# Prefix state as (tokens x weighted keys) x value weights, gate rows between key blocks, output gate around it in plain f32

### Which function is being tuned?

```python
def mlstm_layer(x, g_norm, w_in, b_gates, g_out, w_out, c0, n0, m0):
    proj = rmsnorm(x, g_norm) @ w_in
    q, k, v, o, gates = ...                     # columns of proj; 8 heads, DK = 64, DV = 128
    li, lf = ...                                # log input and log forget gates, from softcap(gates + b_gates)
    h, c, n, m = mlstm_scan(q, k, v, li, lf, c0, n0, m0)
    h = h * lax.rsqrt(jnp.mean(h * h, axis=-1, keepdims=True) + NORM_EPS)
    h = h.reshape(B, T, D_MODEL) * g_out * jax.nn.sigmoid(o)
    return h @ w_out, c, n, m

# in mlstm_scan, per chunk of tokens
        num = jnp.einsum('bhts,bhsv->bhtv', s, vc) + w_inter[..., None] * jnp.einsum('bhtd,bhdv->bhtv', qc, c)
        den = jnp.sum(s, axis=-1) + w_inter * jnp.einsum('bhtd,bhd->bht', qc, n)
        h = num / jnp.maximum(jnp.abs(den), jnp.exp(-m_t))[..., None]
        c_new = decay[..., None, None] * c + jnp.einsum('bhsd,bhsv->bhdv', kc * w_in[..., None], vc)
        n_new = decay[..., None] * n + jnp.einsum('bhsd,bhs->bhd', kc, w_in)
```

### Which lines change?

The prefix values are no longer computed. With X the prefix tokens, K their weighted keys and W the value weights, the prefix state K^T (X W) is computed as (X^T K)^T W: eight products u of 128 input dimensions by 512 key columns over three chunks, each split again into high and low parts and multiplied with the value weights, 256 columns at a time, while those are there for the own tokens' values. The normaliser gets its own narrow product. The tokens and the weighted keys are split into high and low parts for it. The gate rows run between the key blocks, the rows' transposes between the query blocks; all of the output gate is plain f32, six of its blocks before the values and two behind them. The warm-up has 24 transposes.

```diff
-WARM = 15
+WARM = 24
...
-        return ([("wk", g) for g in range(4)] + [("wq", g) for g in range(4)] + [("wv", c, g) for c, g in BY_COLUMN]
-                + [("wo", c, g) for c, g in BY_COLUMN] + [("out", c, g) for c, g in OUT_ORDER] + ffn)
+        return ([("wk", g) for g in range(4)] + [("wq", g) for g in range(4)] + [("wo", 0, g) for g in range(4)]
+                + [("wo", 1, g) for g in range(2)] + [("wv", c, g) for g in range(4) for c in range(2)]
+                + [("wo", 1, g) for g in range(2, 4)] + [("out", c, g) for c, g in OUT_ORDER] + ffn)
...
-    return name[0] in ("v", "va") or name[:2] == ("wo", 1) or name in SEAMS
+    return name[0] in ("v", "va", "wo") or name in SEAMS
...
@@ TensorE @@
+                def gates(ks):
+
+                    parts = [(0, w * P, lambda i, k: xp[:, i, k, 0:w * P])] if w else []
+                    for k in ks:
+                        x_own(k)
+                        for at, width, part in parts + [(1, P, lambda i, k: xh[0][:, i, k, :])]:
+                            out = gates_out[at]
+                            mm(out[0:2 * G_N, 0:width], gsp[:, k, :], part(0, k), start=(k == 0), stop=False)
+                            ins = mm(out[0:G_N, 0:width], gsp[:, k, 0:G_N], part(1, k), start=False, stop=(k == KT - 1))
...
+                for g in range(4):
+                    if g == 2:
+                        gates_out = {i: take(USE[r, "gates", i]) for i in range(0 if w else 1, 2)}
+                        pe.wait_ge(g_split, n + 1)
+                        gates(range(4))
+                    elif g == 3:
+                        gates(range(4, KT))
+                    split_block(b0 + g, 2 * g, 2, HALF, [(outs[t], *chunk(t)) for t in range(w + 1)],
+                                x_last if g == 3 else x_before, x_own)
...
+                output_gate(0, b0 + 8, range(4), take(USE[r, "o", 0]), {1: keys_turned, 2: queries_turned})
...
+                def product(m, out, t):
+
+                    x_hi, x_lo = xt_hi(t)[:, cut(m, P)], xt_low[:, t, cut(m, P)]
+                    hi, lo = kw[:, t, 0, :], kw[:, t, 1, :]
+                    mm(out, x_hi, hi, start=(t == 0), stop=False)
+                    mm(out, x_hi, lo, start=False, stop=False)
+                    ins = mm(out, x_lo, hi, start=False, stop=(t == w - 1))
...
-                        split_block(b0 + 8 + 4 * c + g, 2 * g, 2, HALF, [(outs[t], *chunk(t)) for t in range(w + 1)])
...
-                    for i in range(PAIRS if w else 0):
-                        out = take(USE[r, "st", i])
-                        for t in range(w):
-                            ins = mm(out[:, 0:2 * VW], ktok[:, t, cut(i, P)],
-                                     vtok[:, t, 2 * i:2 * i + 2, :].rearrange("p e c -> p (e c)"), start=(t == 0),
-                                     stop=(t == w - 1))
...
+                        us = [take(USE[r, "u", m]) for m in range(4)]
+                        for t in range(w):
+                            pe.wait_ge(xt_split, chunks + t + 1)
+                            pe.wait_ge(kw_split, chunks + t + 1)
+                            for m in range(4):
+                                product(m, us[m], t)
+
+                        out = take(USE[r, "n"])
+                        for i in range(PAIRS):
+                            for t in range(w):
+                                ins = mm(out[:, i:i + 1], ktok[:, t, cut(i, P)], irst[:, t:t + 1], start=(t == 0), stop=(t == w - 1))
...
+                                mm(sts[c], zero[:, :], kw[:, 0, 0, :], start=True, stop=False)
...
+                            mm(vs[c], xh[0][:, 0, k, :], hi, start=(k == 0), stop=False)
+                            mm(vs[c], xh[0][:, 0, k, :], lo, start=False, stop=False)
+                            ins = mm(vs[c], xh[0][:, 1, k, :], hi, start=False, stop=(k == KT - 1))
...
+                            pe.wait_ge(u_split, made + 2 * g + 2)
+                            for k in (2 * g, 2 * g + 1):
+                                for i in range(2):
+                                    part, last = slice(2 * i * P, 2 * (i + 1) * P), i == 1 and k == KT - 1
+                                    at = slice(k % 2 * HALF + part.start, k % 2 * HALF + part.stop)
+                                    u_hi, u_lo = (uh[:, k % 4, h, cut(2 * c + i, P)] for h in range(2))
+                                    mm(sts[c][:, part], u_hi, whi[:, s, at], start=False, stop=False)
+                                    mm(sts[c][:, part], u_hi, wlo[:, s, at], start=False, stop=False)
+                                    ins = mm(sts[c][:, part], u_lo, whi[:, s, at], start=False, stop=last)
...
+                output_gate(1, b0 + 22, range(2, 4), gate_out, {})
...
@@ ScalarE @@
+                for t in range(w):
+                    a(xt_hi(t), xtok[:, t, :], ACT.Copy).then_inc(xt_high, 1)
...
+                for t in range(w):
+                    act.wait_ge(kw_ready, chunks_before(r) + t + 1)
+                    a(kw[:, t, 0, :], ktok[:, t, :], ACT.Copy).then_inc(kw_high, 1)
...
+                        a(uh[:, m % 4, 0, :], bank(u), ACT.Copy, scale=par[:, C_MIXA + m:C_MIXA + m + 1]).then_inc(u_high, 1)
...
@@ VectorE @@
+                    v.tensor_tensor(xt_low[:, t, :], xtok[:, t, :], fb(xt_hi(t)), ALU.subtract).then_inc(xt_split, 1)
...
+                    v.tensor_tensor(kw[:, t, 1, :], ktok[:, t, :], fb(kw[:, t, 0, :]), ALU.subtract).then_inc(kw_split, 1)
...
+                        ins = v.scalar_tensor_tensor(out=uh[:, m % 4, 1, :], in0=bank(u), scalar=par[:, C_MIXA + m:C_MIXA + m + 1],
+                                                     in1=fb(uh[:, m % 4, 0, :]), op0=ALU.mult, op1=ALU.subtract)
```

More of the change, by code:

```diff
@@ L250, in plan @@
             order.add("xs", (r, "h"), 2)
-            for t in range(w + 1):
-                new("kc", t, full=False)
-            goes_on(3)
+            keys = tuple(new("kc", t, full=False) for t in range(w + 1))
+            goes_on(2)
+            if w:
+                new("gates", 0, full=False)
+            new("gates", 1, full=False)
+            goes_on()
+            if w:
+                filled("gates", 0)
+            filled("gates", 1)
+            new("gt")
             for t in range(w):
@@ L256, in plan @@
             ends("kc", w)
-            new("gates")
             new("qc", full=False)
+            goes_on(2)
+            held = keys
+            new("rows", 0), new("rows", 1)
+            held = ()
             goes_on()
-            new("gt")
-            goes_on(2)
             ends("qc")
-            new("rows", 0), new("rows", 1)
-            held = tuple(new("vc", 0, t, full=False) for t in range(w + 1))
+            new("o", 0, full=False)
+            goes_on()
+            new("kTm")
             goes_on()
@@ L267, in plan @@
             goes_on()
-            new("kTm")
-            goes_on()
+            ends("o", 0)
             new("cols")
-            for t in range(w):
[L272 to L276, removed]
-            goes_on(2)
[L278 to L291, removed]
+            gate = new("o", 1, full=False)
+            held = (gate,)
+            goes_on(2)
+            for g in range(4):
+                if w and g % 2 == 0:
+                    for m in range(4):
+                        new("u", 2 * g + m)
+                    if g == 0:
+                        new("n")
+                for c in range(2):
+                    if g == 0:
+                        held += (new("vc", c, full=False),)
+                        if w:
+                            held += (new("st", c, full=False),)
+                    if g < 3:
+                        goes_on()
+                        continue
+                    if c == 1:
+                        new("s", 0), new("s", 1)
+                    if w:
+                        filled("vc", c)
+                    ends("st" if w else "vc", c)
+                if g == 1:
+                    new("qwT")
+            held = (gate,)
             for i in range(PAIRS):
                 new("num", i)
-            held = (new("o", 1, full=False),)
-            goes_on(2)
-            new("hT", 0)
             goes_on()
@@ L299, in plan @@
             held = ()
+            new("hT", 0)
             if r == 0:
@@ L611, in cut, with xt_hi, products_before @@
             return slice(h * width, (h + 1) * width)
+        def xt_hi(t):
+            return xt_first[:, :] if t == 0 else xt_rest[:, t - 1, :]
+        def products_before(r):
+            return KT * sum(w > 0 for k, w in RUNS[:r] if k == "A")
         def col(name, w, t=0):
@@ L856, in run_a, with x_last @@
                 outs = [take(USE[r, "kc", t]) for t in range(w + 1)]
[L857 to L872, removed]
+                def gates(ks):
[6 more added lines that the diff above has]
+                            ins = mm(out[0:G_N, 0:width], gsp[:, k, 0:G_N], part(1, k), start=False, stop=(k == KT - 1))
```

(182 more changed lines are left out.)

250 lines of the change are left out of this document (137 added, 113 removed).

### What does the profiler show before the change?

One profiled execution on the slowest core, in us unless ns is written; L12 is line 12 of the kernel. 1 busy time (PEld: TensorE's weight loads), 2 busy tenths in 40 slices (PEclk: granted clock), 3 DMA queues, 4 the chain that ended last, 5 costly groups with the idle time before them and its releaser, 6 DMA issues.

```text
span 412.7 us, 5843 instructions; the slowest of 8 cores (409.4 to 412.7 us)
## 1 busy us (share of the span) xinstructions
PE 397.9 (96%) x2159; PEld 323.1 (78%) x2159; DVE 261.4 (63%) x399; ACT 252.5 (61%) x389; POOL 43.3 (10%) x70
## 2 busy tenths in 40 slices
PE   7998999999999999999999999999999999999991
PEld 6786787878667799898898765767769989899980
DVE  3626762416468687767655867676787776765482
ACT  4678534453876767766557755585657766656461
POOL 2540014000032001110101000001000110101200
PEclk9999999999999999999999999999999999999996
DMA  7999997331289999999999999999999999999201
GB/s 224 291 336 341 333 308 263 104 102 52 66 241 279 301 339 348 333 331 310 342 337 337 312 337 348 299 333 338 249 303 321 295 325 331 334 328 330 105 6 57
DMA packets 31606, 112.17 MB, mean 272 GB/s; under 512 B 3880, under 2 KB 3912, under 8 KB 31568
## 3 DMA queue, kind: packets, MB, share of 16 engines
q1 hardware_dynamic: 29808, 107.23, 80.5%
q0 software_dynamic: 1472, 4.18, 3.8%
q10 hardware_dynamic: 288, 0.29, 0.2%
HBM read 109.80 MB, written 1.89 MB: 271 GB/s over the span
## 4 chain that ended last, share of the span: by engine, by line
PE 83%; DVE 6%; DMA 5%; ACT 2%; SPq 2%; issue 1%; ACTq 0%; DVEq 0%
PE banks L802 19%; PE banks L729 11%; PE banks L730 11%; PE banks L731 11%; PE banks L742 8%; DMA xtok<-in_tok 5%; PE banks L837 5%; PE banks L835 5%; PE banks L836 5%; DVE wlo L608 4%; PE banks L748 3%; PE banks L944 1%; ACT whi L1200 1%; PE banks L1120 1%; PE banks L1023 1%; PE banks L1130 1%
## 5 line engine op out<-in xcount | busy, mean ns | idle before, releaser
L608 DVE TENSOR_TENSOR wlo<-wraw,whi 128x1024 fp32r<-128x1024 f32 x131 | 158.4, 1237 | 84.7 <-ACT whi L1200 83.6
L1200 ACT ACTIVATE whi<-wraw 128x1024 fp32r<-128x1024 f32 x131 | 134.6, 1052 | 48.8 <-PE banks L731 32.0
L802 PE MATMUL banks<-xf,wraw 128*128 128x128 f32 x704 | 82.2, 275 | 0.0
L802 PEld LDWEIGHTS banks<-xf,wraw 128*128 128x128 f32 x704 | 80.9, 192 | 0.7
L729 PE MATMUL banks<-whi,xh 128*128 128x512 f32 (+1 forms) x184 | 74.6, 405 | 0.3 <-DVE wlo L608 0.2
L730 PE MATMUL banks<-wlo,xh 128*128 128x512 f32 (+1 forms) x184 | 70.8, 385 | 0.0
L731 PE MATMUL banks<-whi,xh 128*128 128x512 f32 (+1 forms) x184 | 70.8, 385 | 0.0
L729 PEld LDWEIGHTS banks<-whi,xh 128*128 128x128 f32 x184 | 34.6, 188 | 10.1 <-issue 2.9
L730 PEld LDWEIGHTS banks<-wlo,xh 128*128 128x128 f32 x184 | 34.7, 189 | 7.8 <-issue 1.3
L731 PEld LDWEIGHTS banks<-whi,xh 128*128 128x128 f32 x184 | 34.6, 188 | 7.4
L742 PE MATMUL banks<-wraw,xf 128*128 128x512 f32 x80 | 37.1, 596 | 0.1
(11 more groups left out here) (246 smaller groups left out, 410.2 us busy)
## 6 DMA issues: line engine op xcount, KB each, us to landing
wraw<-in_a SPq DMA_DIRECT2D x44, 512.0 KB, 11.2
wraw<-in_v SPq DMA_DIRECT2D x44, 512.0 KB, 12.4
wraw<-in_d SPq DMA_DIRECT2D x32, 512.0 KB, 11.2
wraw<-in_e SPq DMA_DIRECT2D x12, 512.0 KB, 12.9
wraw<-in_wv SPq DMA_DIRECT2D x8, 512.0 KB, 20.2
wraw<-in_wo SPq DMA_DIRECT2D x8, 512.0 KB, 18.4
wraw<-in_out SPq DMA_DIRECT2D x8, 512.0 KB, 13.0
wraw<-in_ka SPq DMA_DIRECT2D x8, 512.0 KB, 12.8
```

Of the source, the lines that this page charges most:

```text
L608: ve.tensor_tensor(wlo[:, s, :], wraw[:, b % NRAW, :], fb(whi[:, s, :]), ALU.subtract).then_inc(w_split, 1)
L802: ins = mm(out["v"][:, cut(i, P)], wraw[:, b % NRAW, cut(k, P)], xf[:, k, :], start=(k == 0), stop=(k == KT - 1))
L1200: a(whi[:, s % NSP, :], wraw[:, c % NRAW, :], ACT.Copy).then_inc(w_high, 1)
```

### How long did it take before?

| | before |
|---|---|
| median of 3 runs | 413.75 us (413.54 to 414.19) |
| the profiled execution | 414.47 us |
| its span on the slowest core | 412.7 us |
| TensorE busy | 397.9 us (96%) |
| VectorE busy | 261.4 us (63%) |
| ScalarE busy | 252.5 us (61%) |
| GpSimd busy | 43.3 us (10%) |
| granted TensorE clock, mean of that core | 0.992 |
| DMA | 112.17 MB, mean 272 GB/s |

### Faster or slower?

The kernel now needs 1.1% more time.

The changed kernel takes 418.12 us (median of 4 runs, 417.9 to 418.73), the kernel before beside it 413.81 us (413.54 to 414.19). The ratio is 1.0106, with a 95% interval of 1.0088 to 1.0123: slower by 4.3 us, where 409.0 us was forecast. The slowest core of the profile spans 416.2 us, against 412.7 us.

A forecast was written before the change was run, and what follows sets the result against it. TensorE's work, corrected for waits, was taken to set the time where the change acts. Terms were summed as -7.5 + 1.6 + 1 - 1 + 1.5 = -4.4 us, perhaps 5, giving 409.0 us, range 406.0 to 412.3 us.

The forecast's parts named there:

- The saving in products: TensorE's products at the change: 38.5 us removed, 30 to 32 us added in their place, so 7 to 8 us less.
- The output gate in plain f32, the gate rows between the key blocks: Output gate's first half in plain f32: 1.6 us more; wait ahead of the gate transposes falls away: 1 us gained.
- 0.5 us at the end: End of the stage: 0.5 us of new waits, as the state's second half is added just ahead of its use.
- The named way to a slower kernel: VectorE and ScalarE fall behind at both product groups, TensorE stands 8 us or more: 417 us; chance of slower 0.11.
- New waits in the middle: New TensorE waits: 0.5 us in the key blocks' end and 0.5 to 1 us at the products.
- After the stage nothing changes: Behind the changed stage nothing changes, so the gain, 4.4 us, perhaps 5, should stay.
- loads that run 16 blocks ahead: After the stage: loads are issued 16 blocks ahead of use, the reason given why the gain should stay; no size given.
- The warm-up, 1 us: Kernel start: warm-up grows from 15 to 24 transposes, pushing the start back by about 1 us.

### Why was the prediction wrong?

**The saving in products: right.** The forecast was 7 to 8 us less of products. 72 products of 512 columns and 96 of 256, 0.23 and 0.12 us apart, are 16.6 and 11.3 us, the narrow ones 2.6 us and the two zero products 0.5 us: 31 us for the 38.5 us that went, so 7.5 us less.

**The output gate in plain f32, the gate rows between the key blocks: right.** The 1.19 us wait ahead of the gate transposes is gone, and two plain blocks still take 3.5 us.

**The end of the stage, "0.5 us at the end": the step that failed, and the main cause.** The forecast allowed 0.5 us of waits at the end of the stage and looked there only for the state's second half. It didn't ask from which PSUM bank the transposes of the gated numerators would now be served. Banks are given out in turn, and one that is still held is passed over. The change takes the transposes' bank after the gate's second half is finished and no longer passes over the gate's bank, so the transposes are given that very bank and wait until ScalarE has emptied it with the tanh: their source is there at 112.06 us, they start at 115.78 us. Behind this 3.89 us wait the granted clock is 0.50 from 116 to 120 us, and the next 3.9 us of work take 6.8 us. With nothing altered but the bank, the ratio to the kernel before fell from 1.0106 to 0.9989, 4.8 us (give or take 1.3 us, as the two ratios are from two chips), which is the whole slowdown. (0.23 and 1.26 us of waits remain there, 1 us more than forecast.) With the bank still shared and the wait filled with 17 idle products, the ratio was 1.0040: some 2.7 us of the 4.8 us are the clock, the rest is the wait.

The bank is not the whole miss. With it put right the kernel is at 0.9989 x 413.8 = 413.3 us, still 4.3 us above the forecast of 409.0 us and a little above the end of its range, 412.3 us. What is known of that part stands in the paragraphs below.

**The named way to a slower kernel, TensorE standing 8 us or more for VectorE and ScalarE at the products, 417 us: not what happened.** The time came out near that figure by another mechanism, the bank. At the products TensorE waited 1.23 us.

**New waits in the middle, 1 to 1.5 us: too low.** They came to 1.03 + 0.71 us at two query blocks and 1.23 us at the second key chunk, 3.0 us, where the kernel before had 0.8 us of such waits, so 2.2 us were new. The first two are weight splits that VectorE does among the rows of the gates, the third the order on VectorE: with the second key chunk's low part moved ahead the wait went from 1.23 to 0.36 us, and the time didn't change measurably.

**The clock: not in the sum.** All prices were taken at the upper level. Besides the drop at 116 us there is one behind the normaliser's narrow products, at 70 us, on two of the eight cores of the changed kernel, the slowest among them, where it costs 1.5 us. With 3 of 12 narrow products left, no core had it; that was one profile, on another chip, so the cause of this drop is likely and not shown.

**The terms together.** On the slowest cores the second half's transposes start 4.3 us later in the changed kernel (122.61 and 118.31 us). Read from the timelines, the start gives +0.7 us, the products -7.5, the plain gate blocks +1.6, the gate wait that fell away -1.2, the new waits +2.2, the clock at 70 us +1.5, the wait for the bank +3.9 and the slowed work behind it +2.9: 4.1 us, so nearly all of the 4.3 us is accounted for.

**"After the stage nothing changes": right for the changed kernel, open for its gain.** The 4.3 us that the slowest core has lost at 122.61 us are 4.3 us still at the second query transposes (274.71 and 270.44 us). With the bank put right the second half's transposes start at 115.9 to 117.4 us on the eight cores, against 116.2 to 118.7 us before, on another chip, so the slowest core is 1.3 us ahead there; at the end 0.5 us is to be seen (ratio 0.9989, 0.9963 to 1.0015), and the uncertainty takes in both 1.3 us and nothing. On four cores a new wait of 1.5 to 2.1 us stands in the attention's query stage, behind ScalarE and weights that come from DMA later than they did before. Whether the change or the other chip makes them late was not tested. The step's reason, loads that run 16 blocks ahead, doesn't hold at 265 us: there ScalarE waits up to 2.02 us for weights in the kernel before too.

**The warm-up, 1 us: right in place, and no loss that can be measured.** The first key product starts at 9.44 us instead of 8.71 us. With 15 warm-up products and the bank put right the ratio was 0.9985, no different from 0.9989 with 24.

### What carries over to other kernels?

When instructions are reordered, ask of each of them again not only when its operands come, but which buffer or bank it will be given and who empties that one last; the releaser in the waits is then an instruction whose result the waiting one doesn't read. A wait of some 4 us on TensorE can cost more than its length, as the products behind it run at the lower clock (here 2.9 us on top of 3.9 us): count both, or fill the wait. An exact count of saved products says little of the time as long as the handovers at the end of the stage aren't followed one by one.

### What did the runs show of the hardware?

A wait of 3.9 us was followed by half the clock on all eight cores, for several us of full work, and 17 idle products of the identity, 3.96 us, prevented it on all eight. Waits of 1.23 and 1.26 us did not bring the clock down at once. In between it went both ways, core by core: the clock fell behind waits of 1.77, 1.92, 2.10, 2.13 and 2.19 us, and stayed up behind others of 1.80, 2.09, 2.39, 2.82 and 2.89 us. So the length of a wait alone doesn't tell whether the clock falls. Twelve f32 products of a single column take 2.6 us, 0.22 us each, nearly as much as a 512-column fp32r product (0.23 us), and three with four columns took 0.58 us.
